# Matrix products with stationary weights, their 256 tokens streamed in descending order

## The edit

A helper makes a view of 256 columns that runs from the last to the first, and the three places that multiply with stationary weights use it for the moving operand and for the PSUM output. Each token still lands in its own column, and every sum has the same terms in the same order. Stationary weights, waits, signals and the number of matmuls are as they were. Lines 423, 436 and 1726 and all other matmuls are not touched.

```diff
+    def back(t, a, n=256):
+
+        return t[:, a + n - 1:a - 1:-1] if a else t[:, n - 1::-1]
+
...
-                ins_ = pe.matmul(bank[:, m * 256:(m + 1) * 256], wt[a][:, kt * w + col + m * 128:kt * w + col + m * 128 + 128],
-                                 act[b][:, k0 + kt, :], start=kt == 0 and i == 0 and start and (m == 0 or not fold),
+                ins_ = pe.matmul(back(bank, m * 256), wt[a][:, kt * w + col + m * 128:kt * w + col + m * 128 + 128],
+                                 back(act[b][:, k0 + kt, :], 0), start=kt == 0 and i == 0 and start and (m == 0 or not fold),
...
-                        ins_ = pe.matmul(where["win", name][:, m * 256:(m + 1) * 256], wt[a][:, c:c + 128], H[b][:, k, :],
+                        ins_ = pe.matmul(back(where["win", name], m * 256), wt[a][:, c:c + 128], back(H[b][:, k, :], 0),
...
-            ins_ = pe.matmul(b[:, m * 256:(m + 1) * 256], wt[a][:, kt * 256 + m * 128:kt * 256 + m * 128 + 128], H[h][:, kt, :],
+            ins_ = pe.matmul(back(b, m * 256), wt[a][:, kt * 256 + m * 128:kt * 256 + m * 128 + 128], back(H[h][:, kt, :], 0),
```

## The computation

```python
nq, nkc, nvc, nks, nvs, nkw, nvw, ngate, cq, ckv, kr, bgate = jnp.split(h @ w_in, IN_OFFSETS, axis=-1)
...
u = causal_conv(h @ w_up) + b_conv                  # 1024 x 5632
x = x + gate_f * ((jax.nn.silu(gt) * val) @ w_down)
...
for layer in range(2):                              # second block
    m = mixer(rms_norm_2(h, ...))                   # h @ w_in, h @ w_pw1 inside
    f = swiglu_ffn(rms_norm_2(h, ...), w_ffn_in[layer], w_ffn_out[layer])
```

## Where the time went without the edit

| what | value |
|---|---|
| median of 3 runs | 1128.4 us (1127.33 to 1128.46) |
| span of the profiled execution | 1128.2 us |
| that execution's instructions | 19183 |
| PE busy | 1103.6 us (98%), 7736 matmuls |
| PEld busy | 1007.7 us (89%) |
| DVE busy | 759.9 us (67%) |
| ACT busy | 592.4 us (53%) |
| chain that ended last, by engine | PE 84%, DVE 10%, ACT 3%, issue 2% |
| granted TensorE clock | 0.9 or more of full speed in all 40 slices; mean 1.00 from 300 to 900 us |
| HBM | 183 GB/s over the span |

### Its profile

The page is one execution under the profiler, slowest core; times in us unless marked ns, Lnnn a source line. Parts: engine busy times, 40 slices in busy tenths (PEclk is TensorE's granted clock), DMA queues, the critical chain, the costliest instruction groups (busy, mean ns, idle before and its releaser), DMA issues.

```text
span 1128.2 us, 19183 instructions
## 1 busy us (share of the span) xinstructions
PE 1103.6 (98%) x7736; PEld 1007.7 (89%) x7736; DVE 759.9 (67%) x1416; ACT 592.4 (53%) x1050; POOL 47.1 (4%) x48
## 2 busy tenths in 40 slices
PE   8999999999899999999999999999999999999998
PEld 7998888888799999779988899997899779999986
DVE  3588787997678877776677666674466466666643
ACT  4475583555576666335346644454474367444542
POOL 0260000010000000110000000000000000000000
PEclk9999999999999999999999999999999999999999
DMA  9955942553345555764443465544544144555440
GB/s 361 384 208 221 372 185 98 201 195 142 113 171 184 187 187 168 277 227 172 153 144 109 162 250 187 187 168 172 186 166 152 71 143 164 191 178 180 156 167 37
DMA packets 30764, 208.12 MB, mean 184 GB/s; under 512 B 3539, under 2 KB 4051, under 8 KB 6997
## 3 DMA queue, kind: packets, MB, share of 16 engines
q1 hardware_dynamic: 30676, 206.91, 50.7%
HBM read 205.85 MB, written 1.05 MB: 183 GB/s over the span
## 4 chain that ended last, share of the span: by engine, by line
PE 84%; DVE 10%; ACT 3%; issue 2%; DMA 0%; SPq 0%; DVEq 0%; ACTq 0%
PE ps L405 46%; PE ps L1726 19%; PE ps L639 3%; PE ps L1504 3%; DVE wlo L364 3%; PE ps L423 2%; DVE tm L578 1%; PE ps L2392 1%; PE ps L2424 1%; PE ps L832 1%; PE ps L1853 1%; ACT whi L356 1%; PE ps L1358 1%; PE ps L436 1%; PE ps L535 0%
## 5 line engine op out<-in xcount | busy, mean ns | idle before, releaser
L364 DVE TENSOR_TENSOR wlo<-raw,whi 128x1024 fp32r<-128x1024 f32 (+2 forms) x328 | 372.5, 1177 | 216.3 <-ACT whi L356 215.8
L356 ACT ACTIVATE whi<-raw 128x1024 fp32r<-128x1024 f32 (+2 forms) x328 | 315.6, 1011 | 161.8 <-PE ps L1726 101.7
L405 PE MATMUL ps<-H_h,whi 128*128 128x256 f32 x1376 | 394.7, 287 | 0.0
L405 PE MATMUL ps<-H_l,whi 128*128 128x256 f32 x1376 | 390.5, 284 | 0.0
L405 PE MATMUL ps<-H_h,wlo 128*128 128x256 f32 x1376 | 390.4, 284 | 0.0
L405 PEld LDWEIGHTS ps<-H_h,whi 128*128 128x128 f32 x1376 | 265.1, 193 | 1.8 <-issue 1.6
L405 PEld LDWEIGHTS ps<-H_l,whi 128*128 128x128 f32 x1376 | 265.0, 193 | 0.7 <-issue 0.5
L405 PEld LDWEIGHTS ps<-H_h,wlo 128*128 128x128 f32 x1376 | 264.8, 192 | 0.0
L1726 PE MATMUL ps<-whi,gl_h 128*128 128x512 f32 x264 | 105.7, 400 | 0.5 <-DVE wlo L364 0.5
L1726 PE MATMUL ps<-wlo,gl_h 128*128 128x512 f32 x264 | 104.7, 397 | 0.0
L1726 PE MATMUL ps<-whi,gl_l 128*128 128x512 f32 x264 | 104.7, 397 | 0.0
(11 more groups left out here) (465 smaller groups left out, 1690.7 us busy)
## 6 DMA issues: line engine op xcount, KB each, us to landing
raw<-f SPq DMA_DIRECT2D x44, 1024.0 KB, 4.8
raw<-win SPq DMA_DIRECT2D x27, 1024.0 KB, 6.8
raw<-ada SPq DMA_DIRECT2D x24, 1024.0 KB, 5.0
raw<-up SPq DMA_DIRECT2D x22, 1024.0 KB, 4.8
raw<-g SPq DMA_DIRECT2D x20, 1024.0 KB, 4.9
raw<-pw SPq DMA_DIRECT2D x12, 1024.0 KB, 4.9
raw<-down SPq DMA_DIRECT2D x10, 1024.0 KB, 5.5
raw<-wa SPq DMA_DIRECT2D x4, 1024.0 KB, 9.5
```

What stands on the lines that cost most here:

```text
L356: act.activation(whi[j % NS][:, a:b], raw_of(key)[:, a:b], ACT.Copy).then_inc(w_hi.hit(key, half), 1)
L364: dve.tensor_tensor(wlo[j % NS][:, a:b], raw_of(key)[:, a:b], whi[j % NS][:, a:b].bitcast(F32), ALU.subtract).then_inc(w_lo.hit(key, half), 1)
L405: ins_ = pe.matmul(bank[:, m * 256:(m + 1) * 256], wt[a][:, kt * w + col + m * 128:kt * w + col + m * 128 + 128], act[b][:, k0 + kt, :], s ...
```

## Measured

New time over old: 0.9943, so faster.

| kernel | median us | lowest to highest | ratio to before |
|---|---|---|---|
| before, 4 runs | 1127.87 | 1127.17 to 1128.46 | |
| changed, 4 runs | 1121.24 | 1119.94 to 1122.85 | 0.9943 (0.9929 to 0.9956) |

The changed kernel is 6.6 us, 0.57%, faster. Its lines are numbered 4 higher: 405 is 409, 1726 is 1730. The rows come from the page of the changed kernel: its busy line, the chain by line, and groups of matmuls and of weight loads (busy us, mean ns of one).

The account below looks back on a forecast made before the run. The prediction took TensorE to bound the kernel where the change acts, lines 405, 639 and 1504, 52% or about 587 us. Its sum was 5100 x 0 ns = 0, so 1128.4 us, with 1118 to 1165 us as the range.

Parts of the forecast that it names:

- the forecast of no change: Matmuls at lines 405, 639 and 1504 keep their interval, so the time stays 1128.4 us; chance 0.5.
- That TensorE bounds the stages and every nanosecond of an interval counts in full: Lines 405, 639 and 1504 hold 52%, about 587 us, of the chain; their matmuls start without idle time before them.
- 51 us for 10 ns on each of 5100 matmuls: Slower case at the three lines: reads or PSUM writes against address order cost more, giving 1179 us; chance of slower 0.33.
- That nothing else moves: The change removes no matmul, wait or byte, and the moments at which banks are handed over stay.
- That the interval is nearly all streaming and a function of the number of columns, so a downward order leaves it alone: At the three lines: 0.12 us for 256 columns, against half of 0.23 us for 512; downward stepping keeps it.
- 5100 x 0 ns: The sum at lines 405, 639 and 1504: 5100 matmuls, each interval unchanged, so 0 and 1128.4 us.
- 13 ns of each 120: 256 columns at 2.4 GHz take 0.107 us, so at most 13 ns of each interval at the three lines could vanish.
- That the gain has a ceiling of 66 us and slower is likelier than faster: At the three lines at most 66 us could vanish, for 1062 us; chances 0.17 for faster, 0.33 for slower.

## Review

### Why the forecast of no change was wrong

**The main cause.** TensorE has next to no idle time in these stages, and the matmuls that stream 256 columns of H past stationary weights start 119.94 ns apart before and 118.33 ns after. Times the 4128 matmuls on H at line 405, and with the smaller terms of the other lines, that is 7.7 us, where 6.6 were measured (1127.87 to 1121.24 us). The interval shrank because the tokens are read in descending order, and not because PSUM is written so: with the reads alone turned the kernel took 1122.5 us (ratio 0.9946), with the writes alone 1127.4 us (0.9992). And descending order is no gain in itself. It changes how the reads of the tokens fall against the reads of the weights that TensorE loads meanwhile; the last part of this is by elimination, below. With all reads upward and H placed 64 bytes further from the weights the interval was 117.7 ns and the kernel took 1115.9 us; with the weights moved along, so that only absolute addresses changed, it was back at 119.9 ns and 1128.5 us; and with H alone 64 bytes further, the changed kernel, tokens and PSUM downward, had 120.0 ns and took 1126.4 us, slower than the all-upward kernel there.

**That TensorE bounds the stages and every nanosecond of an interval counts in full**: right, as far as the runs can tell. The forecast put this as a price, 51 us for 10 ns on each of 5100 matmuls, or 5.1 us for each nanosecond. The mean fell by about 1.5 ns, 7.7 us at that price, and 6.6 us were measured, with an interval of 5.0 to 8.0.

**That nothing else moves**: right. The chain by line, the busy time of VectorE (759.9 and 759.8 us) and of ScalarE (592.4 and 592.2), and the matmuls that were not touched stayed as they were.

**That the interval is nearly all streaming and a function of the number of columns, so a downward order leaves it alone**: this is the step that failed. The sum had 5100 x 0 ns, and the term measured about 1.5 ns, 1.61 on H at line 405. The step came from two upward rates, 0.12 us for 256 columns and 0.23 for 512, that happened to be consistent. The forecast did work out that 13 ns of each 120 are not streaming at 2.4 GHz, and set the gain aside because it saw nothing in the direction that would touch them. The runs show that a part of these 13 ns varies with addresses and order: 256 columns took 117.7, 118.3 or 120.0 ns with the tokens moving, and 113.6 or 119.9 ns with the weights moving, at line 423.

**What the trace before held against it.** Matmuls of one shape at one line did not have one interval. The products on the small pair ckvn at line 405 started 118.3 ns apart on average (some 40 intervals) where those on H took 119.9, and at line 1726 the products on H took 227.6 ns where those on gl, the activations of the feed-forward down projections, took 234.3. The timeline of the kernel before, line 1726 on H, six starts apart, against the 1.40 us that six take on gl:

```profile
295.02 0.39 PE L1726 MATMUL ps<-whi,H_h 128*128 128x512 f32 x1
...
296.38 0.39 PE L1726 MATMUL ps<-whi,H_h 128*128 128x512 f32 x1
```

1.36 us: same code, same shape, same type, 3% apart. Besides their values, the operands differ in where they lie. Had these rows been compared, the interval would have been seen to be no function of the number of columns alone, and a change of the order of the reads to have something to act on, by one to a few nanoseconds for each matmul. The sign could not have been read from them.

**That the gain has a ceiling of 66 us and slower is likelier than faster**: the ceiling holds, but was far too high to guide. The sign was as open as the experiments show, since 64 bytes turn it round. The measured 1121.2 us does lie inside the forecast's 1118 to 1165 us, but that is luck: no mechanism of the forecast stood behind the lower end.

**What the reads of the tokens meet.** The kept traces have stretches in which TensorE works alone. With H moved by 64 bytes, the all-upward kernel has one in the stage near 175 us, and the kernel with tokens and PSUM downward has one in the same stage. First their rows (us, busy of PE, PEld, DVE, ACT and POOL, granted clock, DMA share, GB/s), then two starts of each, twelve apart; upward is line 406, downward line 410.

```profile
174.35:176.93 2.58, 2.58 (x24) 2.58 (x23) 0.00 (x0) 0.00 (x0) 0.00 (x0) 1.00 0.00 0
```
```profile
175.39:178.02 2.63, 2.63 (x24) 2.63 (x23) 0.00 (x0) 0.00 (x0) 0.00 (x0) 1.00 0.00 0
```
```profile
174.34 0.28 PE L406 MATMUL ps<-H_h,whi 128*128 128x256 f32 x1
...
175.75 0.28 PE L406 MATMUL ps<-H_h,whi 128*128 128x256 f32 x1
```
```profile
175.38 0.28 PE L410 MATMUL ps<-H_h,whi 128*128 128x256 f32 x1
...
176.82 0.28 PE L410 MATMUL ps<-H_h,whi 128*128 128x256 f32 x1
```

1.41 against 1.44 us, and 117.8 against 120.0 ns over 22 intervals, with no instruction of VectorE, ScalarE or GpSimd and no transfer under way. So the difference needs no other engine and no transfer. PSUM falls too: its direction alone changed nothing (119.94 ns), and moving the raw and weight buffers, H and all behind it together, while PSUM stayed, changed nothing either (119.93 ns). What is left at the addresses of the weight buffers is TensorE's own weight loads.

**What is not shown.** That it is the weight loads is shown by elimination only: no kernel without them was run, and a pattern that outlasts for 22 starts what set it would look the same. The rule by which an offset gives an interval was not found either; 0, 64 and 160 bytes are three points, and 160 was run once. The Trainium skill, page "TensorE: Matmul & The Clock Gate", section "Step-by-step: what each phase is for", says that loading the next weights takes no SBUF read bandwidth from the running matmul. The elimination speaks against that sentence for these operands, and a kernel without weight loads would have to confirm it. The same page, section "Back-to-back issue gap", gives 262 cycles for 256 columns, an estimate of 109 ns by its formula for a single gap; the runs here have 113 to 120 ns, and the measurement decides.

### What to carry to other kernels

Where TensorE is busy without a gap, compare the starts of matmuls of one shape on different operands before calling their interval fixed. If they differ, operand placement is a variable: a few bytes of padding between the activations and the weights (1.1% here, for one line of code) did twice what the reversed order did (0.57%), and the two must be tried together and not added. A change that shifts a buffer can move such a kernel in either direction (64 bytes made the upward kernel 1.1% faster and the downward one 0.4% slower), so a small gain from an edit that also moves addresses needs a run in which only the addresses move.

### What the runs showed of the hardware

- The interval of matmuls with 256 fp32r columns, in unbroken streams at full clock, was 113.6 to 120.0 ns as the mean of one line's matmuls on H, according to how operands lie to each other and in which order they are read; with 512 columns, 227 to 234 ns. With H moved by 64 bytes and TensorE alone at work it was 117.8 ns upward and 120.0 ns downward.
- Some placements settle into one value that then repeats (120, 120, 120), others into a short cycle (116, 118, 117, 122). Both hold at line 405 over some 4000 matmuls on H, while the load of the other engines and of the transfers changes: the mean before was 119.98 ns where no other engine ran and 119.93 where one did.
- A PSUM output in descending order costs nothing: 256 matmul columns written downward took the same 119.94 ns as upward. A moving operand in descending order took 118.3 ns against 119.9 at one placement and 120.0 against 117.7 at another. The Trainium skill, page "PSUM — Partial Sum Buffer", section "Specifications (TRN2)", says that any access pattern that is not contiguous slows matmuls significantly. A descending pattern over all 256 columns did not (ratio 0.9992); patterns with gaps were not run.
- Shifting the raw and weight buffers and all buffers behind them together by 64 bytes changed nothing that could be measured (1.0004, 0.9994 to 1.0014).
